# Block 1's head in two halves of the features: modulation, norm and the first four projections

**Profile.** How to read it: one execution, slowest core, us unless ns; L and a number is a source line. 1 busy time by engine, 2 the same in 40 slices (tenths; PEclk the granted TensorE clock), 3 DMA queues, 4 the chain that set the end, 5 groups by cost and what they waited for, 6 DMA issues and landing times.

```text
span 1865.9 us, 29902 instructions
## 1 busy us (share of the span) xinstructions
PE 1817.8 (97%) x11182; PEld 1148.9 (62%) x11183; DVE 696.1 (37%) x1448; ACT 443.8 (24%) x1086; POOL 1041.0 (56%) x646
## 2 busy tenths in 40 slices
PE   7998999999999999999999999999999999999999
PEld 4886743333333333333333333777999998799998
DVE  2847332322332222233232232754524216652431
ACT  1235422221221222122121122244211103421100
POOL 0000077777777777777767775004596640059855
PEclk9999999999999999999999999999999999999999
DMA  9974999999999999999999999531355494225553
GB/s 352 353 270 137 358 400 425 426 428 426 424 428 383 427 425 427 426 427 425 425 427 393 428 424 397 177 119 46 115 180 149 111 280 139 68 92 181 165 135 86
DMA packets 195467, 555.33 MB, mean 298 GB/s; under 512 B 13435, under 2 KB 152078, under 8 KB 161470
## 3 DMA queue, kind: packets, MB, share of 16 engines
q1 hardware_dynamic: 190560, 551.02, 76.6%
q10 hardware_dynamic: 4270, 1.98, 0.4%
q0 software_dynamic: 560, 1.25, 0.2%
HBM read 553.16 MB, written 2.64 MB: 298 GB/s over the span
## 4 chain that ended last, share of the span: by engine, by line
PE 65%; DMA 21%; DVE 4%; POOL 4%; issue 4%; ACT 2%; POOLq 0%; SPq 0%; DVEq 0%
PE bank L2259 23%; DMA ring_and_columns<-in_w_up_dram 17%; PE bank L1665 11%; PE bank L1686 6%; POOL ring_and_columns L1601 4%; PE bank L1234 4%; PE bank L2044 3%; DMA anteroom_last<-in_w_up_dram 2%; PE bank L2173 2%; PE bank L2059 2%; PE bank L2039 2%; PE bank L1639 2%; PE bank L1518 2%; PE bank L1622 1%; PE bank L2169 1%
## 5 line engine op out<-in xcount | busy, mean ns | idle before, releaser
L1601 POOL COPY ring_and_columns<-ring_and_columns 128x2048 f32<-128x2048 f32 x248 | 462.7, 1895 | 234.9 <-PE bank L1665 101.9
L1665 PE MATMUL bank<-ring_and_columns,cst 128*64 128x512 f32 x2176 | 479.8, 596 | 10.2 <-POOL ring_and_columns L1601 8.7
L1665 PEld LDWEIGHTS bank<-ring_and_columns,cst 128*64 128x64 f32 x2176 | 151.5, 137 | 335.3 <-issue 286.8
L2259 PE MATMUL bank<-ring_and_columns 128*128 128x136 f32 (+1 forms) x2576 | 296.9, 277 | 0.0
L2259 PEld LDWEIGHTS bank<-ring_and_columns 128*128 128x128 f32 x2576 | 295.2, 191 | 0.3
L1601 POOL COPY ring_and_columns<-anteroom_last 128x2048 f32<-128x2048 f32 x124 | 231.3, 1893 | 68.7 <-DMA anteroom_last<-in_w_up_dram 32.5
L1686 PE MATMUL bank<-ring_and_columns,pass_work 128*64 128x512 f32 x1088 | 241.0, 595 | 5.5 <-DVE pass_work L1788 5.3
L2436 POOL TENSOR_TENSOR ring_and_columns<-ring_and_columns 128x512 f32<-128x512 f32 (+2 forms) x60 | 83.8, 1397 | 271.9 <-ACT out_stats L2449 112.6
L1686 PEld LDWEIGHTS bank<-ring_and_columns,pass_work 128*64 128x64 f32 x1088 | 77.6, 137 | 147.0 <-issue 141.7
L1779 DVE TENSOR_SCALAR pass_work<-bank 128x512 f32<-128x512 f32 x34 | 23.5, 692 | 338.4 <-PE bank L1665 338.4
L1739 ACT ACTIVATE pass_work<-pass_work 128x512 f32<-128x512 f32 x34 | 21.5, 632 | 471.5 <-DVE pass_work L1779 471.5
(11 more groups left out here) (557 smaller groups left out, 2128.1 us busy)
## 6 DMA issues: line engine op xcount, KB each, us to landing
ring_and_columns<-in_w_up_dram SPq DMA_DIRECT2D x97, 2048.0 KB, 10.6
ring_and_columns<-in_w_down_dram SPq DMA_DIRECT2D x33, 2048.0 KB, 10.6
anteroom_last<-in_w_up_dram SPq DMA_DIRECT2D x31, 2048.0 KB, 10.6
anteroom_last<-in_w_down_dram SPq DMA_DIRECT2D x31, 2048.0 KB, 10.7
ring_and_columns<-in_w_gu_dram SPq DMA_DIRECT2D x44, 1024.0 KB, 6.3
ring_and_columns<-in_w_in_dram SPq DMA_DIRECT2D x33, 1024.0 KB, 12.1
ring_and_columns<-in_w_down_dram SPq DMA_DIRECT2D x32, 704.0 KB, 6.8
ring_and_columns<-in_w_ada_dram SPq DMA_DIRECT2D x8, 2048.0 KB, 14.7
```

The lines of the kernel that those rows point to most:

```text
L1601: pool.tensor_copy(ring[:, k, :], anteroom(j % ANTE)[:, SLOT * half:SLOT * half + SLOT]).then_inc(ante_copied, 1)
L1665: ins = mm(bank[CAP * g:CAP * g + CAP, 0:WIDE], xe[:, k, :], ring[:, k, a:a + WIDE], start=False, stop=(k == CHUNKS - 1))
L2259: ins = mm(pb[bank][:, h * m:h * m + h], w[:, k, P * m:P * m + P], moving[k], start=(first and m == 0 and k == 0), stop=(last and m == ms[ ...
```

**Old kernel.**

| | us |
|---|---|
| median of 3 runs | 1867.06 (1863.55 to 1870.21) |
| the profiled execution, its own time | 1867.76 |
| its span from the first to the last instruction | 1865.9 |
| TensorE busy | 1817.8 (97%) |
| DVE, ScalarE, GpSimd busy | 696.1, 443.8, 1041.0 |

**Computes.**

```python
mod = jnp.dot(jax.nn.silu(c), w_ada[l]) + b_ada[l]
sh1, sc1, gt1, sh2, sc2, gt2 = [m[:, None, :] for m in jnp.split(mod, 6, axis=-1)]
h = rmsnorm(x, g_pre_mix[l]) * (1.0 + sc1) + sh1
z = jnp.dot(h, w_in[l])
(q_m, k_m, v_m, o_m, i_m, f_m, q_a, kc_a, vc_a, ks_a, vs_a, kw_a, vw_a, g_a) = jnp.split(z, split_at, axis=-1)
qk = jax.nn.silu(causal_depthwise_conv(jnp.concatenate([q_m, k_m], axis=-1), conv_qk[l]))
...
y_m = mlstm(mh(q_m), mh(k_m), mh(v_m), ...)
y_a = nsa(q_a, kc, vc, ks_a, vs_a, kw_a, vw_a, sigmoid(g_a), rel_bias)
y = jnp.dot(jnp.concatenate([y_m, y_a], axis=-1), w_out[l])
```

**Change tried.** The eight rows of `w_ada` become eight slabs by halves of the output features: `mod` 0 to 3 bring the columns of `sh1` and `sc1` for features 0 to 511 (two chunks of 128 input features in each slab, as two transfers of 512 KB), `mod` 4 to 7 those for features 512 to 1023. `w_in` slabs 0 to 3 become four slabs of another cut: `first` 0 and 1 hold rows 0 to 511 of 512 columns each, `second` 0 and 1 rows 512 to 1023. TensorE makes the first half of `mod`, DVE the first four chunks of `h` (`normed_half(0)`), and TensorE accumulates the first half of units 0 to 3 in four PSUM banks (`half_unit(j, 0, ...)`), with `modulation(4)` to `modulation(7)` in between. Then comes the second half of everything. The gates' products follow all four units, the gates' picks stand inside the next unit, and `modulation_columns` have new places (`COLUMNS_AFTER`). Of the twelve `keep_busy` products before the first unit four stay.

```diff
-    order = [("mod", k) for k in range(CHUNKS)]
-    for j in range(13):
-        order.append(("w_in", j))
-        if j in PAIR_AFTER:
-            order.append(("ada", 4 + PAIR_AFTER.index(j)))
+    order = [("mod", k) for k in range(4)] + [("first", 0), ("mod", 4), ("mod", 5), ("first", 1), ("mod", 6), ("mod", 7)]
+    order += [("second", 0), ("second", 1), ("ada", 4)]
+    for p, j in enumerate(range(HALVED, 12, 2)):
+        order += [("w_in", j), ("w_in", j + 1), ("ada", 5 + p)]
+    order += [("ada", 9), ("w_in", 12)]
     return order + [("w_out", 0), ("ada", 10), ("ada", 11)] + [("w_out", j) for j in range(1, 4)]
...
-PAIR_AFTER = (1, 3, 5, 7, 9, 11)
+COLUMNS_AFTER = {5: 4, 6: 5, 8: 6, 9: 7, 11: 8, 12: 9}
...
             kind, j = next(key for key, (at, wide) in EARLY_AT.items() if at <= n < at + wide)
+            if kind == "first":
+                return s["ada_made"], 2 * j + 2
+            if kind == "second":
+                return s["z_made"], 2 * j + 2
             if kind in ("mod", "ada"):
                 return s["ada_used"], j + 1 if kind == "mod" else CHUNKS + j - 3
             return (s["z_made"], column_place(j) + 1) if kind == "w_in" else (s["y_made"], j + 1)
...
                 if kind == "mod":
-                    sp.dma_start(early_row(kind, j), w_ada[0, P * j:P * j + P, 0:SLOT]).then_inc(slot_in[n % EARLY_SLOTS], 16)
+                    for k in range(2):
+                        a = P * (2 * (j % 4) + k)
+                        cols = w_ada[0, a:a + P, 0:2 * D].rearrange("p (s f n) -> p s f n", s=2, f=2)[:, :, j // 4, :]
+                        sp.dma_start(mod_slab(j)[:, k, :, :], cols).then_inc(slot_in[n % EARLY_SLOTS], 16)
...
+            def normed_half(half):
+                a = 4 * half
...
+                dve.wait_ge(s["ada_used"], a + 4)
+                dve.tensor_copy(MR[:, half, :], pb[6][:]).then_inc(s["rows_copied"], 1)
+                dve.wait_ge(s["ada_made"], 2 * half + 1)
...
+                for k in range(a, a + 4):
+                    ts(hv[:, k, :], xv[:, k, :], A1[:, k:k + 1], mod[:, k:k + 1], ALU.mult, ALU.add).then_inc(s["h_ready"], 1)
...
-            for j in range(7):
+            half_unit(0, 0, (0, 1))
+            half_unit(1, 0, (0, 1)).then_inc(s["ada_made"], 1)
+            modulation(4)
+            modulation(5)
+            half_unit(2, 0, (0, 1))
+            modulation(6)
+            pe.wait_ge(s["small_in"], 16 * N_POS)
+            tp(pb[4][:, n1:n1 + 64], POSR[:], ident[0:64, 0:64]).then_inc(s["params_turned"], 1)
+            modulation(7)
+            half_unit(3, 0, (0,))
+            first_columns(1)
+            half_unit(3, 0, (1,)).then_inc(s["ada_made"], 1)
+            for j in range(HALVED):
+                half_unit(j, 1, (0, 1)).then_inc(s["z_made"], 1)
+            gate_products()
+            for j in range(HALVED, 7):
                 column_unit(column_place(j), j)
                 next_pair(j)
-                if j == 1:
-                    gate_products()
-                if j == 2:
-                    gate_picks()
-                if j == 4:
+                if j == 5:
                     turn_gate_rows()
```

More of the change, by code:

```diff
@@ L203, with transfers @@
 W_IN_COLS = [0, 256, 512, 768, C_KC, C_QA, C_QA + 256, C_KS, C_KW, 1024, 1280, 1536, 1792]
+def transfers(kind):
+    return 2 if kind == "mod" else 1
 def filled_before(slot):
-    return sum(1 for n, _ in EARLY_AT.values() if n % EARLY_SLOTS == slot)
+    return sum(transfers(kind) for (kind, _), (n, _) in EARLY_AT.items() if n % EARLY_SLOTS == slot)
 SEMS = """consts_in params_in x_in bias_rows_in small_in xr_in
@@ L438, in slab_src @@
                 return w_in[0, :, W_IN_COLS[j]:W_IN_COLS[j] + 256].rearrange("(k p) n -> p k n", p=P)
+            if kind in ("first", "second"):
+                a = (0, D // 2)[kind == "second"]
+                return w_in[0, a:a + D // 2, 512 * j:512 * j + 512].rearrange("(k p) n -> p k n", p=P)
             return w_out[0, :, 256 * j:256 * j + 256].rearrange("(k p) n -> p k n", p=P)
@@ L468, in early_in @@
             slot = at % EARLY_SLOTS
[L469 removed]
+            return slot_in[slot], 16 * sum(transfers(other) for (other, _), (n, _) in EARLY_AT.items() if n % EARLY_SLOTS == slot and n <= at)
         def early_used(n):
             kind, j = next(key for key, (at, wide) in EARLY_AT.items() if at <= n < at + wide)
+            if kind == "first":
+                return s["ada_made"], 2 * j + 2
+            if kind == "second":
+                return s["z_made"], 2 * j + 2
             if kind in ("mod", "ada"):
@@ L1157, in arrive, with modulation @@
                 return early_slab(kind, j)
[L1159 to L1165, removed]
+            def modulation(j):
+                pe.wait_ge(*early_in("mod", j))
+                w = mod_slab(j)
+                if j == 4:
+                    pe.wait_ge(s["rows_copied"], 1)
+                for k in range(2):
+                    for side in range(2):
+                        g, c = 32 * (2 * k + side), 2 * (j % 4) + k
+                        ins = mm(pb[6][g:g + 32, :], sc[:, c:c + 1].broadcast_to([P, 32]), w[:, k, side, :],
+                                 start=(j % 4 == 0), stop=(j % 4 == 3), skip_group_check=True)
                 ins.then_inc(s["ada_used"], 1)
@@ L1172, in keep_busy, with first_columns @@
                     mm(bank[:, 0:S], ident, both, start=True, stop=True)
-            def first_columns():
-                pe.wait_ge(s["rows_copied"], 1)
+            def first_columns(half):
+                pe.wait_ge(s["rows_copied"], half + 1)
                 for i in range(4):
-                    ins = mm(pb[4][:, MOD_AT + i:MOD_AT + 16:4], MR[:, 0, P * i:P * i + P], share[:], start=True, stop=True)
+                    a = MOD_AT + 4 * half + i
+                    ins = mm(pb[4][:, a:MOD_AT + 16:8], MR[:, half, P * i:P * i + P], share[:], start=True, stop=True)
                 ins.then_inc(s["ada_made"], 1)
@@ L1207, in tensor_block1 @@
             pe.wait_ge(s["trel_copied"], 1)
[L1208 to L1211, removed]
+            modulation(2)
             pe.wait_ge(s["params_in"], 16 * N_PARAM)
[L1213 to L1216, removed]
+            tp(pb[4][:, 0:n1], PR1[:], ident[0:n1, 0:n1]).then_inc(s["params_turned"], 1)
+            modulation(3)
             keep_busy(pb[7], 2)
@@ L1259, in gate_picks, with half_unit @@
                 ins.then_inc(s["z_made"], 1)
+            def half_unit(j, half, ms):
+                pe.wait_ge(*early_in(("first", "second")[half], j // 2))
+                w = half_slab(("first", "second")[half], j // 2)
+                for m in ms:
+                    for k in range(4):
+                        chunk = 4 * half + k
+                        if j == 0 and m == 0:
+                            pe.wait_ge(s["h_ready"], chunk + 1)
+                        a = 256 * (j % 2) + P * m
+                        ins = mm(unit(j)[:, S * m:S * m + S], w[:, k, a:a + P], hv[:, chunk, :], start=(chunk == 0 and m == 0),
+                                 stop=(chunk == CHUNKS - 1), skip_group_check=True)
+                return ins
             def column_unit(u, j):
```

81 lines of the change are left out of this document (39 added, 42 removed).

**After the run.** Change in run time: +0.21%.

The changed kernel took 1871.07 us (median of 20 runs, 1867.19 to 1878.03) beside 1866.53 for the kernel before (20 runs on the same chip). The ratio, which goes by all runs and not by the two medians (4.5 us apart), is 1.0021 [1.0014, 1.0028], or 3.9 us by 1866.53, so it is slower, by less than the 0.3% that the prediction called the border. Its profiled execution took 1872.76 us, 5.0 more than that of before, with a span of 1871.0.

A forecast was written before the change was run, and what follows sets the result against it. TensorE and the DMA engines were both taken as full up to `value_unit(0)`, and `turn_cmp` as setting what follows. Load 5.2 plus clock 0.5 gave 5.7 us slower: 1867.06 + 5.7 = 1872.8 us, range 1868.5 to 1878.

The forecast's parts named there:

- The start: TensorE's first half unit at 25.9 us, 7.4 sooner; `value_unit(0)` ends at 112.1 in place of 114.2, keeping 2.1 us.
- The rival of a price for each transfer: Rival: four extra first-half transfers cost 2.3 us each in the load queue, all 9.2 us later, 1882 us; chance 0.06.
- The late load: `ada` 9 issued at 112.1 us, landing at 120.2; `modulation_rows(9)` starts 5.2 later and `turn_cmp` comes at 131.5.
- The first stop: Ahead of `spread_rows(2)`: TensorE, free at 112.9 us, stands 5.2 us for `modulation_rows(8)` and two decays, until 118.1.
- The clock: Behind TensorE's stops, a low stretch of 3.2 us costs 1.6 of work; 0.5 us counted, bounds 0 and 3.2.
- this first stop is hidden behind the load: `value_unit(1)` ends at 128.2 us, or 129.8 with the low clock, before `ada` 9's path lets `turn_cmp` start at 131.5.
- The second stop: TensorE's wait ahead of `turn_cmp`, 3.3 us, or 1.7 us after a low clock behind the wait at `spread_rows(2)`.
- the one to one: The kernel's time was counted as the shift of `turn_cmp`, one to one: 5.7 us slower.
- a slab that comes 2 us late: Rival: a slab 2 us late in TensorE's 80.9 us; 8.4 to 10.4 slower, chance 0.14 shared with the full clock cost.
- the clock in full: Rival: both stops' low clock costs in full; 8.4 to 10.4 us slower, chance 0.14 shared with the late slab.
- What moves `turn_cmp` moves all that follows: From 126.36 us on, everything on TensorE up to the heads queues behind `turn_cmp`, so its shift of 5.7 us carries over.
- TensorE's gain arrives: Rival: if DVE's chain did not end last at `turn_cmp`, TensorE's 2.1 us would arrive, 1865.0 us; chance 0.12.

The follow-up runs named there:

- run 4: The kernel before, with SP holding `ada` 9 back until `value_unit(0)` has ended: 1877.64 us, ratio 1.0064 [1.0044, 1.0084].
- run 7: The changed kernel with `modulation_rows(8)` alone moved on DVE, behind `decay(1)` and ahead of `modulation_rows(9)`: 1875.0 us, ratio 1.0038 [1.0020, 1.0055].
- run 5: The changed kernel with unread `keep_busy` products added, six ahead of `spread_rows(2)` and eight ahead of `turn_cmp`: 1873.21 us, ratio 1.0033 [1.0020, 1.0046].
- run 8: The changed kernel with `modulation_rows(9)` alone moved on DVE, behind the step that writes `cmp_prob`: 1872.04 us, ratio 1.0029 [1.0018, 1.0041].
- run 2: The changed kernel, loads untouched, with `modulation_rows(8)` moved on DVE behind the two decays and `modulation_rows(9)` behind `cmp_prob`: 1861.86 us, ratio 0.9978 [0.9966, 0.9991].
- run 3: The kernel before with `modulation_rows(8)` moved on DVE behind the two decays and `modulation_rows(9)` behind `cmp_prob`: 1867.09 us, ratio 1.0003 [0.9991, 1.0016].
- runs 1: The changed kernel with `ada` 7 loaded ahead of `w_in` 8 and 9 and everything behind it moved up: 1867.11 us, ratio 1.0005 [0.9994, 1.0016].

**Why the prediction was right, and where only partly.**

**The start: right in its times, in part by luck.** The first unit was forecast at 25.9 and came at 26.06; `value_unit(0)` was forecast to end at 112.1 and ended at 112.06. The rate was a little better than assumed: from 13.4 to 28.6 us the trace shows 384 GB/s, where I had taken 369 for 2 KB pieces and the earlier trace rows shows 410 for 8 KB. The rival of a price for each transfer falls with it: slab 3 of `w_ada`, forecast for 19.7, landed at about 18.9. That 25.9 came out so close is in part luck, as two misses cancel. The turn of `x` ended at 19.77 us and not at 20.5, and modulation 2 behind it took 1.94 us in place of the 1.07 in the sum:

```profile
19.70 1.94 PE L1196 MATMUL bank<-ring_and_columns,silu_c 128*32 128x512 f32 x8
```

So modulation 3 ended at 23.05 (21.95 + 1.10), forecast for 22.9. What slowed modulation 2 isn't shown: the granted clock reads 1.00 there, as it does for the row of 1.94 us in the earlier trace rows, which the prediction took for a sign of the low clock.

**The late load: right in place and size.** `ada` 9 was forecast to be issued at 112.1, to land at 120.2 and to release `turn_cmp` at 131.5; it was issued at 112.1, landed at 120.3, and `cmp_prob` was written at 131.64. Run 4 shows the cause on its own, with 11.33 us from the start of `modulation_rows(9)` to `turn_cmp` (123.96 to 135.29), and run 7 shows it in the changed kernel with the first stop gone (120.50 to 131.82). The price of the load from issue to landing was 8.1 us here and in runs 5 and 8, and 9.1 to 9.2 in runs 2, 4 and 7, with `w_in` 12 and `w_out` 0 issued right behind it in each; my upper bound of 8.5 was too low for the second group, and what parts the two isn't shown.

**The first stop: right in cause, its length mis-sized.** `spread_rows(2)` waits behind `modulation_rows(8)`, as forecast, 3.7 us instead of 5.2. `ada` 8 came at 109.1 and not at 110.8. By my estimate 1.4 of these 1.7 us lie at the start: slab 0 had landed at 10.5 in place of 11.0, and at 384 GB/s a slab takes 2.73 us and not 2.84, eight times.

**The clock: mis-sized, and this is the step that failed.** I put one low stretch of 3.2 us behind the first stop, with 1.6 us of work lost, and so had TensorE ready for `turn_cmp` at 129.8, 1.7 us before the load's branch. The low stretch was 13.5 us long, and `spread_rows`, `cmp_scores` and `value_unit(1)` took 15.5 us (116.56 to 132.05) in place of the 10.1 in the sum. So "this first stop is hidden behind the load" holds only as the greater of two equal branches. The second stop, forecast at 1.7 to 3.3 us, isn't there, because TensorE was later than the load's branch. The sum came out right for `turn_cmp` (5.7 against 5.69 us), as the delay is the later of the two branches and both came at 131.6 to 132.1. That its last 0.5 us fits is luck: it was put down to the clock behind a second stop, and what came instead is TensorE's own late end, 0.4 us behind the load's branch. Nor does the time bear out the one to one: 5.7 was forecast, 3.9 [2.6, 5.2] measured. Whoever had acted on the prediction and moved only the load off the path would have won nothing (run 8). One price among the rivals was added wrongly: a slab that comes 2 us late gives 5.7 + 2 = 7.7 us by itself; 8.4 is the clock in full, and 10.4 takes both.

The Trainium skill, "TensorE: Matmul & The Clock Gate", section "HAM oscillation — how this bites in real kernels", describes a TensorE that waits for data and comes back at the lower clock, where the slowed work costs double. Run 4 and run 7 agree nearly for `turn_cmp`: 1.91 in place of 1.07 us, 1.8 times as long, behind stops of 8.1 us. The slow `value_unit(1)` in runs 2 and 3 isn't that case, as no row there shows a wait.

**"What moves `turn_cmp` moves all that follows": right up to 223 us, not one to one behind it.** In the kernel before, the first product that reads `h_rows_sb` starts at 223.03 us; in the changed one at 228.69, 5.66 later. The large product behind it ran longer, in a low-clock stretch again:

```profile
228.69 1.94 PE L1670 MATMUL bank<-h_rows_sb,psel 128*64 128x512 f32 x8 [0.18 <-DVE psel L1128]
...
234.63 10.00 PE L1713 MATMUL bank<-ring_and_columns,cst 128*64 128x512 f32 x32 [1.42 <-ACT cst L611]
```

```profile
228.98 8.52 PE L1665 MATMUL bank<-ring_and_columns,cst 128*64 128x512 f32 x32 [1.43 <-ACT cst L589]
```

The last row is that product in the kernel before, where the low stretch lasted 3.2 us and not 6.6. Other stretches go the other way: between 1269 and 1294 us the kernel before has two of over 3 us at 0.50 that the changed one lacks in its profiled execution, as all eight runs do in theirs, and at the end the difference is 5.1 us of span. The timed difference is 3.9 [2.6, 5.2], so 0.5 to 3.1 us of the 5.7 didn't arrive on average. Runs of one kernel differ by 7 us (before) and 11 us (changed), and one profile of each doesn't show how often a low stretch comes at a given place; that part stays open.

**The rival "TensorE's gain arrives" was a real one.** It didn't happen in the changed kernel, but it is what run 2 gives: forecast as 1865.0, 2.1 us under before; measured 4.1 [1.7, 6.3] under. The halves were a gain that two waits hid.

**What to carry to other kernels.**

When an order of loads is rewritten, go through every load that now takes over another's slot, also those 80 us behind the change, and ask who frees that slot and what on the waiting engine stands in line behind the load. Where a stop and a late load run side by side to the same point, cost both up to that point with the clock that the stop leaves, and remove both; removing one of two equal branches shows no gain, and says nothing on whether it mattered. Work that is needed only much later (here two slabs added up on DVE) belongs behind the step that the bounding engine waits for; in run 3, where neither load was late, that alone showed no gain.

**What was not expected of the hardware.**

The granted clock fell to 0.50 also with no stop of TensorE ahead of it. In run 2 no row between 107.7 and 132 us has idle time, and still `value_unit(1)` took 8.86 us, with a mean clock of 0.80 and a DMA share of 1.08:

```profile
110.00:114.00 4.00, 4.00 (x33) 3.44 (x32) 3.82 (x6) 0.60 (x1) 0.00 (x0) 1.00 0.35 67
115.20:123.80 8.60, 8.60 (x32) 7.09 (x32) 7.75 (x25) 1.45 (x3) 1.41 (x2) 0.80 1.08 371
```

What ran just ahead of it were `modulation_columns`, `spread_rows` and `cmp_scores`, products of 1 to 15 columns among them. The same 8.86 us stands in runs 1, 3, 4 and 7, while the kernel before, with the same instructions there, took 7.17 at full clock. Of the ten profiles only that of the kernel before has no low stretch between 114 and 136 us; run 4, whose TensorE has the same instructions as the kernel before, has one of a little over 3 us ahead of the stop for its late load. So the 10.1 us that the prediction took from the earlier trace rows may be the rarer case. Low stretches at this place lasted from a little over 3 us (runs 3 and 4) to 13.5 (the changed kernel). What decides between these wasn't found: run 5's extra products ahead of the small ones didn't keep the clock up.
